# An experts sum and two norms made by token row and then turned, with a raw ring of twelve slabs

**Profile.** How to read it: one execution, slowest core, us unless ns; L and a number is a source line. 1 busy time by engine, 2 the same in 40 slices (tenths; PEclk the granted TensorE clock), 3 DMA queues, 4 the chain that set the end, 5 groups by cost and what they waited for, 6 DMA issues and landing times. The chain is left out here.

```text
span 2247.5 us, 36913 instructions
## 1 busy us (share of the span) xinstructions
PE 2000.2 (89%) x14774; PEld 1695.9 (75%) x14774; DVE 1309.5 (58%) x1935; ACT 945.0 (42%) x1473; POOL 717.9 (32%) x382
## 2 busy tenths in 40 slices
PE   6999988798799997798999887688899979999797
PEld 4777644565677775598999666588679979999684
DVE  3779645432788887402999566565431157877402
ACT  4333258523787876521222453224333143332322
POOL 2443300231121211143444155321035425555341
PEclk8999989999899999899999988798889999999899
DMA  4222210122899998023223113210132212222231
GB/s 175 86 80 88 73 40 1 38 85 84 335 340 368 337 354 302 28 94 114 95 94 125 47 38 106 44 27 19 40 109 90 85 54 89 94 94 86 66 103 38
DMA packets 88338, 256.42 MB, mean 114 GB/s; under 512 B 26176, under 2 KB 27344, under 8 KB 87424
## 3 DMA queue, kind: packets, MB, share of 16 engines
q1 hardware_dynamic: 84448, 244.23, 31.8%
q0 software_dynamic: 3744, 10.11, 1.3%
HBM read 235.43 MB, written 18.87 MB: 113 GB/s over the span
## 5 line engine op out<-in xcount | busy, mean ns | idle before, releaser
L1481 DVE TENSOR_TENSOR moe_wlo<-moe_ring,moe_whi 128x1024 fp32r<-128x1024 f32 x198 | 234.6, 1221 | 51.4 <-ACT moe_whi L1477 49.2
L520 PE MATMUL acc<-h_xhi,h_whi 128*128 128x264 f32 x816 | 235.6, 289 | 18.4 <-DVE h_xlo L455 12.4
L520 PE MATMUL acc<-h_xlo,h_whi 128*128 128x264 f32 x816 | 234.1, 287 | 0.0
L520 PE MATMUL acc<-h_xhi,h_wlo 128*128 128x264 f32 x816 | 233.9, 287 | 0.0
L1477 ACT ACTIVATE moe_whi<-moe_ring 128x1024 fp32r<-128x1024 f32 x198 | 205.3, 1058 | 58.5 <-DMA moe_ring<-moe_slabs 37.5
L520 PE MATMUL acc<-ff_xhi,ff_whi 128*128 128x258 f32 x704 | 200.9, 285 | 9.2 <-DVE ff_xlo L455 9.2
L520 PE MATMUL acc<-ff_xhi,ff_wlo 128*128 128x258 f32 x704 | 199.9, 284 | 0.0
L520 PE MATMUL acc<-ff_xlo,ff_whi 128*128 128x258 f32 x704 | 199.8, 284 | 0.0
L394 POOL TENSOR_TENSOR h_wlo<-ring,h_whi 128x1024 fp32r<-128x1024 f32 x51 | 122.5, 2403 | 194.7 <-ACT h_whi L386 194.7
L520 PEld LDWEIGHTS acc<-h_xhi,h_whi 128*128 128x128 f32 x816 | 156.7, 192 | 20.1 <-POOL h_wlo L394 16.7
L1915 DVE SCALAR_TENSOR_TENSOR acc<-cp,par,acc 128x528 f32<-128x528 f32 x232 | 159.2, 766 | 0.0
(11 more groups left out here) (495 smaller groups left out, 5168.7 us busy)
## 6 DMA issues: line engine op xcount, KB each, us to landing
ring<-slabs SPq DMA_DIRECT2D x213, 512.0 KB, 3.4
moe_ring<-moe_slabs SPq DMA_DIRECT2D x198, 512.0 KB, 5.2
tok_rows<-h_tok SPq DMA_DIRECT2D x5, 512.0 KB, 4.3
h_spill<-x2r SPq DMA_DIRECT2D x1, 2112.0 KB, 6.6
v_spill<-rw_v SPq DMA_DIRECT2D x1, 2112.0 KB, 7.9
y_spill<-cp SPq DMA_DIRECT2D x8, 264.0 KB, 4.6
rw_v<-v_spill SPq DMA_DIRECT2D x1, 2112.0 KB, 8.1
x2r<-h_spill SPq DMA_DIRECT2D x1, 2112.0 KB
```

What stands on the lines that cost most here:

```text
L520: mm = nc.tensor.matmul(acc[j][0:rows, s, 0:t1 - t0], wp[:, at:at + rows], xp[:, t0:t1], start=(k == 0 and m == 0), stop=(k == kt - 1 and ...
L1481: tensor_tensor(wlo[u % AHEAD][:, :], ringm[u % AHEAD][:, :], whi[u % AHEAD][:, :].bitcast(F32), ALU.subtract).then_inc(w_lo[u % 2], 1)
```

**Starting point.**

| what | value |
|---|---|
| median of 3 runs | 2253.13 us (2251.43 to 2254.93) |
| profiled execution | 2249.33 us, span 2247.5 us, mean granted clock 0.938 |
| TensorE busy | 2000.2 us (89%) |
| VectorE busy | 1309.5 us (58%) |
| ScalarE busy | 945.0 us (42%) |
| GpSimd busy | 717.9 us (32%) |
| DMA | 256.42 MB, mean 114 GB/s over the span |
| TensorE busy in 920 to 930, 930 to 940, 940 to 950 us | 10.00, 1.43, 6.37 us |
| issues of raw expert slabs | 198, 512 KB each |

**Reference program.**

```python
def hybrid_layer(x, ...):                      # first block, 512 tokens, D_MODEL = 1024
    ...
    h2 = rmsnorm(x, norm_ffn_g).reshape(b * s, d)
    m = hierarchical_moe(h2, ...)              # two experts of one group for each token
    return x + m.reshape(b, s, d)

def first_block(x, ...):
    ...
    return rmsnorm(x, final_norm_g)            # x * rsqrt(mean(x^2) + 1e-6) * g

def second_block(x, meta_tokens, ...):
    h = layer_norm(jnp.concatenate([meta, x], axis=1), ln_in_g, ln_in_b)   # eps 1e-5
    p = h @ w_in[l]                            # the projection that conv_in begins
    ...
```

**Change tried.** Three things change. The raw slabs of the experts have a ring of twelve (`MOE_RAW`) while their halves keep six; SyncE loads twelve ahead, and the end of a pass waits for all twelve. `route` also turns `xt` into token rows `x1`. The block that turned the experts' rows is gone. `enter_second` works by token row: VectorE adds the experts' rows, ScalarE squares with an accumulator, VectorE applies the gain and sums in one operation, ScalarE squares the centred row with an accumulator, VectorE normalises, and TensorE turns the row into the eight banks. The meta rows are normed apart and come from DRAM. The projection's first block reads the turned rows from the banks, applies gain and bias in the rounding itself, and VectorE makes the first two slabs' remainders.

```diff
+MOE_RAW = 12
...
+            def dve(self, dve, n):
+
+                self.next_low = n + 1
+                dve.wait_ge(hi_made, split_rank[n] + 1)
+                nc.vector.tensor_tensor(self.lo[n % self.depth][:, :], ring[n % RING][:, :],
                                         self.hi[n % self.depth][:, :].bitcast(F32), ALU.subtract).then_inc(lo_made, 1)
...
-        def enter_second(xt, h, c2, root):
+        def enter_second(x1, h, c2, turned):
...
+                x = [sbt(ex, f"ent_x{t}", [P, D]) for t in range(4)]
+                xm, gain = sbt(ex, "ent_meta", [META, D]), sbt(ex, "ent_gain", [P, D])
...
+                    sp.dma_start(xm[:, :], meta_rows).then_inc(meta_in, 16)
+                    sp.dma_start(gain[:, :], final_row.to_broadcast([P, D])).then_inc(gain_in, 16)
+                    for t in range(4):
+                        sp.dma_start(x[t][:, :], moe_d[t * P:(t + 1) * P, :]).then_inc(came[t], 16)
...
+                    pe.wait_ge(m_normed, 1)
                     for k in range(KD):
+                        mm = nc.tensor.transpose(bank(7)[:, META * k:META * k + META], xm[:, k * P:(k + 1) * P],
+                                                 k0("ident")[0:META, 0:META])
+                    mm.then_inc(m_turned, 1)
+                    for t in range(4):
+                        pe.wait_ge(normed, t + 1)
+                        for k in range(KD):
+                            if t == 0 and k == 7:
+                                pe.wait_ge(m_out, KD)
+                            mm = nc.tensor.transpose(bank(k)[:, t * P:(t + 1) * P], x[t][:, k * P:(k + 1) * P], k0("ident"))
+                            if t == 3:
+                                mm.then_inc(turned, 1)
 
                 @b.scalar
                 def _(act):
+                    nc.scalar.activation(dummy[:, :], k0("eps", 1, EPS_RMS), ACT.Sqrt)
+                    act.wait_ge(m_centred, 1)
+                    nc.scalar.activation(spare_m[:, :], xm[:, :], ACT.Square, bias=of_meta[:, 1:2], accum_out=of_meta[:, 2:3]).then_inc(m_squared, 1)
+                    act.wait_ge(m_squared, 1)
+                    nc.scalar.activation(of_meta[:, 3:4], of_meta[:, 2:3], ACT.Sqrt, scale=1.0 / D,
+                                         bias=k0("eps", 1, EPS_LN)[0:META, :]).then_inc(m_rooted, 1)
+                    act.wait_ge(m_turned, 1)
                     for k in range(KD):
+                        nc.scalar.activation(h[:, k, 0:META], bank(7)[:, META * k:META * k + META], ACT.Identity,
+                                             scale=pcol("ln_in_g", k), bias=pcol("ln_in_b", k)).then_inc(m_out, 1)
+
+                    def rooted_variance(t):
+                        act.wait_ge(eased, t + 1)
+                        act.wait_ge(centred, t + 1)
+                        nc.scalar.activation(one(root, t), one(var, t), ACT.Sqrt, scale=1.0 / D, bias=one(ease, t)).then_inc(rooted, 1)
+
+                    for t in range(4):
+                        act.wait_ge(added, t + 1)
+                        if t:
+                            act.wait_ge(squared, t)
+                        nc.scalar.activation(spare[0][:, :], x[t][:, :], ACT.Square, accum_out=one(sq, t)).then_inc(squared, 1)
+                        if t:
+                            rooted_variance(t - 1)
+                        act.wait_ge(gained, t + 1)
+                        nc.scalar.activation(spare[1][:, :], x[t][:, :], ACT.Square, bias=one(minus, t), accum_out=one(var, t)).then_inc(centred, 1)
+                    rooted_variance(3)
 
                 @b.vector
                 def _(dve):
+                    v = nc.vector
+                    L = lambda ins: link("dve", dve, ins)
+                    dve.wait_ge(meta_in, 16)
+                    L(v.tensor_reduce(of_meta[:, 0:1], xm[:, :], AX, ALU.add))
+                    v.tensor_scalar(of_meta[:, 1:2], of_meta[:, 0:1], -1.0 / D, None, ALU.mult).then_inc(m_centred, 1)
+                    dve.wait_ge(m_rooted, 1)
+                    L(v.reciprocal(of_meta[:, 3:4], of_meta[:, 3:4]))
+                    dve.wait_ge(m_centred, 1)
+                    v.tensor_scalar(xm[:, :], xm[:, :], of_meta[:, 1:2], of_meta[:, 3:4], ALU.add, ALU.mult).then_inc(m_normed, 1)
+                    dve.wait_ge(gain_in, 16)
+
+                    def scaled(t):
+                        dve.wait_ge(came[t], 16)
+                        v.tensor_tensor(x[t][:, :], x[t][:, :], x1[:, t, :], ALU.add).then_inc(added, 1)
+                        dve.wait_ge(squared, t + 1)
+                        L(v.tensor_tensor_reduce(x[t][:, :], x[t][:, :], gain[:, :], 1.0, 0.0, ALU.mult, ALU.add, one(total, t)))
+                        v.tensor_scalar(one(minus, t), one(total, t), -1.0 / D, None, ALU.mult).then_inc(gained, 1)
+                        v.tensor_scalar(one(ease, t), one(sq, t), EPS_OF_LN / D, EPS_OF_LN * EPS_OF_RMS, ALU.mult, ALU.add).then_inc(eased, 1)
+
+                    def normal(t):
+                        dve.wait_ge(rooted, t + 1)
+                        L(v.reciprocal(one(root, t), one(root, t)))
+                        dve.wait_ge(gained, t + 1)
+                        v.tensor_scalar(x[t][:, :], x[t][:, :], one(minus, t), one(root, t), ALU.add, ALU.mult).then_inc(normed, 1)
+
+                    for t in range(4):
+                        scaled(t)
+                        if t:
+                            normal(t - 1)
+                    normal(3)
...
+                    for i in range(8):
+                        if i < 4:
+                            pe.wait_ge(parted, i + 5)
+                        else:
+                            pe.wait_ge(x_parted, i - 3)
+                        tok, half = i // 2, i % 2
+                        for q in range(4):
+                            mm = nc.tensor.transpose(acc[i % 4][:, 0, q * P:(q + 1) * P],
+                                                     xt[:, 4 * half + q, tok * P:(tok + 1) * P], k0("ident"))
+                        mm.then_inc(x_turned, 1)
...
+                    def x_rows(i):
+                        act.wait_ge(x_turned, i + 1)
+                        nc.scalar.activation(x1[:, i // 2, i % 2 * 512:i % 2 * 512 + 512], acc[i % 4][:, 0, :], ACT.Copy).then_inc(x_parted, 1)
...
-                    act.wait_ge(slab_here[u % AHEAD], n * (16 * PER // AHEAD) + 16 * (u // AHEAD + 1))
+                    act.wait_ge(slab_here[u % RAW], n * (16 * PER // RAW) + 16 * (u // RAW + 1))
                     if not first:
                         act.wait_ge(w_used, n * PER + u - AHEAD + 1)
-                    nc.scalar.activation(whi[u % AHEAD][:, :], ringm[u % AHEAD][:, :], ACT.Copy).then_inc(w_hi, 1)
+                    nc.scalar.activation(whi[u % AHEAD][:, :], ringm[u % RAW][:, :], ACT.Copy).then_inc(w_hi, 1)
...
-                            load(g, u + AHEAD)
+                            load(g, u + RAW)
...
+                        for j in range(RAW):
+                            dve.wait_ge(slab_here[j], ps * (16 * GROUPS * PER // RAW) + 16 * (GROUPS * PER // RAW + 1))
...
-            m_turned, m_added = sem("moe_turned", True), sem("moe_added", True)
...
-                        if k >= 4:
-                            pe.wait_ge(m_added, k - 3)
-                        for t in range(4):
-                            mm = nc.tensor.transpose(bank(k % 4)[:, t * P:(t + 1) * P], mt[t][:, k * P:(k + 1) * P], k0("ident"))
-                        mm.then_inc(m_turned, 1)
-
-                @b.vector
-                def _(dve):
-                    for k in range(KD):
-                        dve.wait_ge(m_turned, k + 1)
-                        nc.vector.tensor_tensor(xt[:, k, :], xt[:, k, :], bank(k % 4), ALU.add).then_inc(m_added, 1)
...
-                hx.start(lambda q: h[:, q, :], (lambda q: nc.vector.tensor_tensor(h[:, q, :], h[:, q, :], wa[:, :], ALU.mult),
-                                                ACT.Identity, lambda q: pcol("ln_in_g", q), lambda q: pcol("ln_in_b", q)))
+                hx.start(lambda q: h[:, q, :])
+                from_turned = lambda q: acc[q // 2][:, q % 2, :]
+                first_slabs = slab_range("conv_in")[:2]
+                meta_hi, full_made = sem("h_meta_hi"), [sem("h_full_even"), sem("h_full_odd")]
...
+                        pe.wait_ge(x_lo, hx.base + 2)
...
-                        w.begin(act, ["conv_in"], hx)
+                        def round_turned(q):
+                            act.wait_ge(h_turned, q + 1)
+                            nc.scalar.activation(hx.hi[:, q, META:], from_turned(q), ACT.Identity, scale=pcol("ln_in_g", q),
+                                                 bias=pcol("ln_in_b", q)).then_inc(x_hi, 1)
+                            if q % 2:
+                                nc.scalar.activation(h[:, q, META:], from_turned(q), ACT.Identity, scale=pcol("ln_in_g", q),
```

(124 more changed lines are left out.)

15 lines of the change are left out of this document (8 added, 7 removed).

**Forecast.** The prediction took DMA engines and TensorE as nearly level in the experts stage and everything behind it as serial. Its terms, 4 - 1 + 12.5 + 1 = 16.5 us saved, gave 2237 us, range 2228 to 2248.

**After the run.**

| | before | changed |
|---|---|---|
| first comparison, median | 2252.28 us (4 runs, 2242.66 to 2254.93) | 2226.13 us (4 runs, 2215.96 to 2237.74) |
| ratio, 95% interval | | 0.99 [0.9853, 0.9948] |
| second comparison, median | 2250.92 us (18 runs) | 2226.24 us (5 runs), ratio 0.9916 [0.9882, 0.995] |
| profiled execution, span | 2249.33 us, 2247.5 us | 2231.33 us, 2229.6 us |

The account below looks back on a forecast made before the run.

Parts of the forecast that it names:

- the entry: Behind the experts: serial 49.6 us from issue of the row loads to the projection's first matmul, to shrink by some 12.5 us.
- The row chain: Behind the experts: 5.3 us per token tile, four times 21 us, first projection matmul at about 929, saving some 12.5 us.
- The first row's start: Behind the experts: after two small loads, first rows and the meta rows' norm done about 898.5, with issue at 892.02.
- The turns of x in the router: Router: new turns on TensorE and ScalarE run beside VectorE's chain of small operations and should cost nothing.
- the ring's term: Experts stage: the ring of twelve adds no bandwidth, only smooths short waits; credited 4 us over eight groups.
- the first row gather: Experts stage: six more slabs in flight compete with this gather, costing 1 us.
- nearly level: Experts stage: DMA engines busy 0.96 of the time at 347 GB/s, TensorE busy 38.12 of 40 us.
- ScalarE's short waits: Experts stage: some 28 us of short waits for raw slabs, by an engine that has slack itself.
- The smoother start of the projection: Projection's start: the slab's remainder on VectorE smooths it, for 1 us more saved.

**Why the prediction was right, and where it was not.**

**The time.** 2237 us was forecast from 2253, by 16.5 us saved, with a range of 2228 to 2248. The profiled executions differ by 18.0 us, the medians by 26.2 and 24.7. The median of 2226.1 lies 1.9 us under the range; the ratio of 0.99 on the kernel before's 2252.28 us gives 2229.8, inside it. The direction and the larger part (the entry) held. That the profiled executions came within 1.5 us of the forecast is luck in part: the stretches that the change touches became shorter by 25.1 us (8.4 in the stage, 14.5 in the entry, 2.2 at the projection's start), and the code ahead of and behind them took 7.2 us longer without having changed but for the turns of x.

**The main cause** is the entry behind the experts. The old one waited for four row tiles, turned them, added, took a mean by matmuls, squared, took sums by matmuls, and made root and reciprocal, each step over all 512 tokens and most of them waiting for the whole of the step before: VectorE, for one, waited 11.5 us for the mean, and its reciprocal over 128x528 took 3.45 us. The new one pipelines four token tiles between ScalarE and VectorE, and the reciprocal of a tile's root, now one column, takes 0.15 us. From the last rows' evacuation to the first matmul of the projection it took 54.9 us before and 40.4 us after. With the deeper ring alone and the old entry it stayed at 54.9; in the five other profiles with the new entry it was 40.1 to 40.7, with a ring of six as well as of twelve. So it saves 14.5 us; of the rest of the change only the first slab's remainder on VectorE touches it, by 0.3 us (4.45 instead of 4.72 us from the slab's rounding to the first matmul). The new entry was tried as a whole, so how its saving divides between the pipelining and the cheaper steps is not shown.

**The row chain** was forecast at 5.3 us a tile and 37 us from the block's first issue to the first matmul (892.02 to 929). Measured were 4.75 us a tile and 34.9 us (886.74 to 921.61). The normalisation, taken at VectorE's 1.2 us for a sum of two tiles, took 0.81 us with scalars from a column. The saving, forecast at 12.5 us, was therefore 14.5.

**The first row's start** was forecast 6.5 us behind the block's first issue and came 7.0 us behind it (886.74 to 893.75). The meta rows' norm was not in the way: VectorE still waited 0.97 us for the rows.

**The turns of x in the router** were forecast to cost nothing. From the router's first issue to the first slab's it took 16.7 us before (542.50 to 559.21) and 16.7 us after (545.46 to 562.15). Nothing it was. The 2.9 us that the changed kernel had lost by then arose ahead of the router, in unchanged code, and two variants of the changed kernel do not have them (first slab at 559.1 and 559.4 us).

**The step that failed is the size of the ring's term:** 4 us for smoothing less 1 us for the first row gather. With the ring put back to six and everything else changed the stage took 326.9 us, with twelve 319.1 and 320.7, and the kernel 2233.8 against 2226.2 us; with the ring alone in the kernel before, the stage fell from 327.5 to 320.6. So the ring is worth 6 to 8 us of the stage. Part of that spread is the start of the stage, which varied by 2 us of itself. Between the first and the last group's evacuation 7.6 us went: the ring is 5.4 of them when it is put back to six in the changed kernel, and 6.7 when it is alone in the kernel before. The rest, 2.1 and 0.8 us, is the earlier place of one silu and one hidden product in ScalarE's and VectorE's queues, which the prediction did not price at all. The gather cost nothing: the first expert matmul came 15.4 and 16.2 us behind the first slab's issue with six, and 15.4 to 16.2 us in the five runs with twelve.

Two arguments failed with it. The first was that TensorE and the DMA engines are nearly level, with a DMA share of 0.96 at 347 GB/s. In the kernel before, four windows of 4 us moved 409 to 418 GB/s, so the loads could come faster than a ring of six asked for them.

The second was that ScalarE's short waits are an idle engine's own affair. Each of VectorE's slab remainders waits for ScalarE's rounding, and in VectorE's queue behind four of them stand the hidden product of an expert and the remainder of the tile before, which TensorE waits for. The timeline of the kernel before, where the third hidden tile's turn was due:

```profile
630.43 4.74 DVE L1481 TENSOR_TENSOR moe_wlo<-moe_ring,moe_whi 128x1024 fp32r<-128x1024 f32 x4
...
630.98 1.06 ACT L1477 ACTIVATE moe_whi<-moe_ring 128x1024 fp32r<-128x1024 f32 x1 [0.58 <-DMA moe_ring<-moe_slabs]
...
632.85 1.06 ACT L1477 ACTIVATE moe_whi<-moe_ring 128x1024 fp32r<-128x1024 f32 x1 [0.81 <-DMA moe_ring<-moe_slabs]
...
633.81 0.36 ACT L1607 ACTIVATE silu<-acc 128x256 f32<-128x256 f32 x1
...
635.08 0.48 DVE L1679 SCALAR_TENSOR_TENSOR hid<-silu,comb_slots,acc 128x256 f32<-128x256 f32 x1
...
636.04 0.42 PE L1546 MATMUL acc<-c,hid 128*128 128x128 f32 x2 [1.97 <-DVE hid_t_lo L1685]
...
636.69 0.63 PE L1537 MATMUL acc<-moe_whi,h_slots_lo 128*128 128x512 f32 x1
```

Two late slabs held ScalarE up by 1.39 us; the last rounding ended at 633.91, and VectorE's fourth remainder began at 633.94. TensorE idled 1.97 us, and the matmuls behind it took 0.63 us instead of 0.39. That is the lower of the two clocks. The silu was not what the rest waited for: it was done at 634.17, and VectorE came to the hidden product at 635.08, straight from its remainders. Ahead of the longest idle of this kernel the wait shows:

```profile
828.46 1.23 DVE L1481 TENSOR_TENSOR moe_wlo<-moe_ring,moe_whi 128x1024 fp32r<-128x1024 f32 x1 [0.41 <-ACT moe_whi L1477]
...
830.56 0.41 PE L1546 MATMUL acc<-c,hid 128*128 128x128 f32 x2 [2.35 <-DVE hid_t_lo L1685]
```

In the changed kernel ScalarE is ahead, the four remainders take 4.62 us, and the hidden product begins 2.5 us behind the silu's end; TensorE still idles, by VectorE's queue alone:

```profile
632.54 4.62 DVE L1546 TENSOR_TENSOR moe_wlo<-moe_ring,moe_whi 128x1024 fp32r<-128x1024 f32 x4
...
634.22 0.37 ACT L1672 ACTIVATE silu<-acc 128x256 f32<-128x256 f32 x1
...
637.08 0.47 DVE L1745 SCALAR_TENSOR_TENSOR hid<-silu,comb_slots,acc 128x256 f32<-128x256 f32 x1
...
638.03 0.41 PE L1611 MATMUL acc<-c,hid 128*128 128x128 f32 x2 [1.82 <-DVE hid_t_lo L1751]
```

TensorE idles at this place once in each of seven groups. TensorE's waits in the steady part, before and after:

```profile
PE acc L1546 <- DVE hid_t_lo L1685: 13.8, 7, 2.4
PE acc L1559 <- DVE hid_t_lo L1685: 0.9, 3, 0.4
```

```profile
PE acc L1611 <- DVE hid_t_lo L1751: 12.7, 7, 1.8
```

Before, the idles were 2.0, 1.9, 1.8, 2.1, 1.8, 2.4 and 1.8 us, and the clock fell behind the three longest (a granted clock of 0.57 in the 4 us from 636 and from 752). With twelve in the changed kernel all seven were 1.8 us and it never fell. In the two kernels with a ring of six, VectorE stood still ahead of its fourth remainder in five of the fourteen groups, for 0.02 to 0.41 us, and its four remainders took 4.74 to 5.12 us. These five are the ones with idles of 1.97 to 2.35 us in TensorE and a fall behind them; in the nine others the remainders took 4.62 to 4.67 us, TensorE idled 1.79 to 1.87 us, and the clock stayed. Length alone does not decide, though: with a ring of eight the clock fell behind two idles of 1.86 us. The Trainium skill, "TensorE: Matmul & The Clock Gate" (section "What's actually happening"), says that a monitor sets the share of clock pulses by how busy TensorE has been lately and that there are just the two levels. The traces agree: their granted clock is 0.5 or 1.0 throughout, and each of the seven falls in the steady parts stood behind an idle of TensorE.

So the steady part's 7.6 us can be split. TensorE was busy 257.75 of 272.60 us before and 252.34 of 265.00 us after, for the same 1176 recorded matmuls: 5.4 us less of longer matmuls, 2.2 us less of idling. The falls make nearly all of the 5.4. With the ring of twelve alone in the kernel before TensorE was busy 253.00 us and the clock never fell, so three falls cost 4.8 us, 1.6 each, and the old order of silu 0.6. The other runs agree: with a ring of eight TensorE was busy 255.62 us, with two falls, so 1.6 us each; with six in the changed kernel 255.83 us, two falls, 1.7 us each.

**The smoother start of the projection** was forecast at 1 us and put down to the slabs' remainders on VectorE. From its first matmul to the first sigmoid it took 20.6 us in both runs with the old entry and 16.7 to 18.4 us in the six with the new one. These six fall into two kinds: 16.7 and 16.8 us in two of them, and 18.2 to 18.4 us in the four in which the clock fell behind a wait of 1.8 us that all six have at the same place (its cause is told at the end). With the remainders back on GpSimd it took 18.2 us, so they are not the reason. What stays is that the operand is rounded straight out of the turned banks, with no multiplication by the root before it; that was not tried by itself. The forecast for this stretch was 1 us and it gave 2 to 4, not by the cause that was named.

**Open:** the medians differ by 24.7 and 26.2 us, the lengths in the traces by 17.9. The changed kernel's own runs spread over 22 us (2215.96 to 2237.74) and both profiled ones lay above the medians (2231.33 and 2234.56). The interval of the second ratio, 0.9882 to 0.995, is 11 to 27 us and holds all three figures. Behind the projection's start the two kernels' traces differ by 2.1 us the other way. For the same 11104 matmuls there TensorE was busy 1180.0 us in the changed kernel and 1176.3 before, and 1176.3 again in the changed kernel with a ring of six, where the stretch took 1304.3 us. So the difference does not come with the change in every execution, and the longer busy time of the same matmuls points at the clock; no run isolated it.

**What to carry to other kernels.**

A norm over few tokens that stands alone between two stages is paid in dependent steps, so split it by rows into tiles that two engines hand to each other rather than by operation over the whole. Price an in-order engine's waits by what stands behind them, in its queue and in the queue of the engine that it feeds, not by its share of busy time. And where TensorE already idles at a fixed place in each period, a wait of a few tenths more can cost its clock as well (1.6 to 1.7 us for each fall here): look at the granted clock in windows of a few microseconds, since 40 us windows showed only 0.96 here.

**What the runs showed of the hardware that was not expected.**

VectorE's remainder of an operand tile (128x528) took 0.70 us as a rule, and the last two of eight together 3.50 us, with one of 2.87 us. GpSimd's remainder of a slab ran over it. The timeline of the changed kernel, of VectorE and of GpSimd:

```profile
928.02 3.50 DVE L463 TENSOR_TENSOR h_xlo<-x2r,h_xhi 128x528 fp32r<-128x528 f32 x2
```

```profile
928.50 2.45 POOL L395 TENSOR_TENSOR h_wlo<-ring,h_whi 128x1024 fp32r<-128x1024 f32 x1 [44.86 <-ACT h_whi L387]
```

The second of the two, begun at 928.6, ended at 931.5, behind GpSimd's end at 930.95, and TensorE waited 1.79 us for it. The same stands in all six profiles with the new entry: 2.87 us for that remainder, 1.77 to 1.79 us of waiting, and in four of them a fall of the clock behind it, which is the difference between 16.7 and 18.4 us up to the first sigmoid. The Trainium skill, "SBUF — State Buffer" (section "SBUF: two separate sides"), says that VectorE and GpSimd share a pair of ports that one of them holds for a whole instruction while the other stands still; the trace agrees: 2.87 us is close to the sum of 0.70 us for the operation and 2.3 us that GpSimd, which had begun first, still had to run.

With a ring of twelve the DMA engines moved 405 to 411 GB/s in each 5 us window from 585 to 610 us, early in the stage. Over the steady part, at a DMA share of 0.95 each time, they moved 347 GB/s in the kernel before, 352 with a ring of eight and 356 with twelve. The slabs are the same, so these three figures follow the stage's length. A DMA share near 1 was no proof that the loads could not come faster: at a share of 1.02 to 1.03 the first windows moved 405 to 411.
